# A transformer layer on eight cores: a new order of the mixer's work, and its output loaded by transposing DMAs

## The diff under test

`wl` loads each 128-token tile with a transposing DMA on the sync queue, so that `hT` holds it with the features on the partitions; `wo` reads `hT` directly, and the transposes and copies `wt` are gone. `wl` of a block asks only for the attention output of its own half of the sequence. In the order: the last attention tiles of sequence 1 (group 1, query tiles 2 and 3) move from block 5 into block 6; the loads of the second sequence's compression weights (`cl`) lie further apart; the mLSTM's row preparation (`lr1`, `lr2`) is cut into single items; the load of the second pair of chunks (`lq`) is issued earlier; in a chunk the state update (`ls`) stands ahead of the output's squares (`le`); in block 0 a matmul pair starts one tile earlier.

```diff
--- before.py
+++ after.py
@@ -262,13 +262,11 @@
                     put(0, "sq", 0, t)
                 if 1 <= t < 9:
                     put(0, "hn", "sq", 0, t - 1)
-                if t >= 6 and early:
+                if t >= 5 and early:
                     uv(k, *early.pop(0)[1:])
             put(0, "const1")
         elif ff == "f2":
             for t in range(11):
-                if t < 8:
-                    put(0.45, "wt", k, t)
                 if t < 3:
                     put(0, "xin", k, 5 + t)
                 if 1 <= t < 9:
@@ -375,15 +373,18 @@
     put(1, "ll", s)
     put(0, "lq", s, 0)
     put(6, "gap", s)
-    put(8, "lr1", s)
-    put(16, "lr2", s)
+    for n in range(3):
+        put(3, "lr1", s, n)
+    for n in range(5):
+        put(3.5, "lr2", s, n)
     put(4, "lr3", s)
+    put(0, "lq", s, 1)
     put(0, "lv", s, 0)
     put(0, "lv", s, 1)
     put(6, "gap", s)
     put(3, "la", s, 0)
     for c in range(16):
-        if c % 2 == 0 and c < 14:
+        if c % 2 == 0 and 0 < c < 14:
             put(0, "lq", s, c // 2 + 1)
         if c < 14:
             put(0, "lv", s, c + 2)
@@ -392,9 +393,9 @@
         if c:
             put(1.5, "lf", s, c - 1)
         put(2.5, "lb", s, c)
-        put(1.5, "le", s, c)
         if c < 15:
             put(1.5, "ls", s, c)
+        put(1.5, "le", s, c)
     put(3, "gap", s)
     put(1.5, "lf", s, 15)
     for g in range(2):
@@ -476,7 +477,7 @@
     dense, marks = dense_items()
     plain = [it for _, it in dense]
     e0 = before_us(dense, marks[("kv", 3)], 45.0)
-    e1 = before_us(dense, marks[("in", 6)], 30.0)
+    e1 = before_us(dense, marks[("in", 6)], 38.0)
     order = []
     at = 0
     for n in range(5):
@@ -488,11 +489,14 @@
     order += merged(dense, marks[("uv", 2)], e0, mixer_items(0)) + [("wl", 4)]
     at = e0
     for n in range(5):
-        order += [("cl", 1, n)] + plain[at:at + 2]
-        at += 2
+        order += plain[at:e0 + 6 + 3 * n] + [("cl", 1, n)]
+        at = e0 + 6 + 3 * n
     order += plain[at:marks[("kv", 3)]]
     order += merged(dense, marks[("kv", 3)], marks[("in", 4)], compress_items(1))
-    order += merged(dense, marks[("in", 4)], e1, mixer_items(1)) + plain[e1:]
+    late = mixer_items(1)
+    half = 1 + [it for _, it in late].index(("no", 1, 1, 1))
+    e2 = before_us(dense, marks[("in", 7)], 35.0)
+    order += merged(dense, marks[("in", 4)], e1, late[:half]) + merged(dense, e1, e2, late[half:]) + plain[e2:]
     return order
 
 
@@ -806,19 +810,14 @@
                                     rhs=wt[:, kk, 0:24], start=(kk == 0), stop=(kk == 7))
             ins.then_inc(S("pg").sem, S("pg").mark(k))
 
-        def wt_(k, t):
-            e.wait_ge(S(f"mt{t // 2}"), k)
-            bk = fbank(("wt", k, t), (S("mc"), k, t))[:, :].bitcast(BF16)
-            transposes(bk, hT[:, t, :, :].rearrange("p k i -> p (k i)"), "wt", (k, t))
-
         def wo(k, t):
-            e.wait_ge(S("mc"), k, t)
+            e.wait_ge(S(f"mt{t // 2}"), k, t // 2 * 2 + 1)
             wsb = w2b if k == 4 else h2T
             e.wait_ge(S("wout1" if k == 4 else "wout2"))
             for half in range(2):
                 bk = fbank(("wo", k, t, half), (S("woa"), k, t, half))
                 for kk in range(8):
-                    ins = pe.matmul(bk[:, :], lhsT=stg[t % 4][:, kk * 128:(kk + 1) * 128],
+                    ins = pe.matmul(bk[:, :], lhsT=hT[:, t, kk, :],
                                     rhs=wsb[:, kk, half * 512:(half + 1) * 512], start=(kk == 0), stop=(kk == 7))
                 ins.then_inc(S("wo").sem, S("wo").mark(k, t, half))
 
...
@@ -1148,17 +1145,6 @@
             act.activation(out=qpre[n % 2][:, 3:1027], in_=cacc[:], func=AF.Tanh).then_inc(
                 S("ct").sem, S("ct").mark(k, name, grp))
 
-        def wt_(k, t):
-            e.wait_ge(S("wt"), k, t)
-            if t >= 4:
-                e.wait_ge(S("wo"), k, t - 4, 1)
-            elif k > 4:
-                e.wait_ge(S("wo"), k - 1, 4 + t, 1)
-            else:
-                e.wait_ge(S(f"st{t}"), *last_stage(3, t))
-            act.copy(out=stg[t % 4][:], in_=fbanks.get(("wt", k, t))[:, :].bitcast(BF16)).then_inc(
-                S("mc").sem, S("mc").mark(k, t))
-
         def ch(s, kvi, hc):
             e.wait_ge(S("cbias"), 1)
             for g in range(2):
@@ -1182,17 +1168,21 @@
                     act.mul(out=Rg[g][0:127, 33:97], in_=bk[0:127, 0:64], mul=0.5).then_inc(
                         S("kc").sem, S("kc").mark(s, kvi, g))
 
-        def lr1(s):
-            if s == 0:
-                e.wait_ge(S("c_sp"), 7)
-                e.wait_ge(S("nbf"))
-            e.wait_ge(S("ll"), s, 1)
-            act.activation(out=rowI[:], in_=rowI[:], func=AF.Identity, bias=b_i[:, 0:1], scale=1.0)
-            act.activation(out=rowN[:], in_=rowN[:], func=AF.Exp, bias=nb_f[:, 0:1], scale=-1.0).then_inc(
-                S("lnf").sem, S("lnf").mark(s, 0))
-            e.wait_ge(S("lnf"), s, 0)
-            act.activation(out=rowN[:], in_=rowN[:], func=AF.Ln, bias=1.0, scale=1.0).then_inc(
-                S("lnf").sem, S("lnf").mark(s, 1))
+        def lr1(s, n):
+            if n == 0:
+                if s == 0:
+                    e.wait_ge(S("c_sp"), 7)
+                    e.wait_ge(S("nbf"))
+                e.wait_ge(S("ll"), s, 1)
+                act.activation(out=rowN[:], in_=rowN[:], func=AF.Exp, bias=nb_f[:, 0:1], scale=-1.0).then_inc(
+                    S("lnf").sem, S("lnf").mark(s, 0))
+            elif n == 1:
+                e.wait_ge(S("lnf"), s, 0)
+                act.activation(out=rowN[:], in_=rowN[:], func=AF.Ln, bias=1.0, scale=1.0).then_inc(
+                    S("lnf").sem, S("lnf").mark(s, 1))
+            else:
+                act.activation(out=rowI[:], in_=rowI[:], func=AF.Identity, bias=b_i[:, 0:1], scale=1.0).then_inc(
+                    S("lnf").sem, S("lnf").mark(s, 2))
 
         def lr3(s):
             e.wait_ge(S("ltx"), s)
...
@@ -1441,22 +1429,28 @@
-        def lr2(s):
-            e.wait_ge(S("lnf"), s, 1)
-            dve.tensor_tensor_scan(out=rowA[:], data0=rowN[:], data1=rowN[:], initial=0.0, op0=ALU.add,
-                                   op1=ALU.max).then_inc(S("row").sem, S("row").mark(s, 1))
...
+        def lr2(s, n):
+            if n == 0:
+                e.wait_ge(S("lnf"), s, 1)
+                dve.tensor_tensor_scan(out=rowA[:], data0=rowN[:], data1=rowN[:], initial=0.0, op0=ALU.add,
+                                       op1=ALU.max).then_inc(S("row").sem, S("row").mark(s, 1))
+            elif n == 1:
+                e.wait_ge(S("row"), s, 1)
+                e.wait_ge(S("lnf"), s, 2)
...
@@ -1925,14 +1919,13 @@
         def wl(k):
             s, b = BLK[k][1:]
             e.wait_ge(S("v"), k - 1, 21, 1)
-            e.wait_ge(S("nso"), s, 1, 3)
+            e.wait_ge(S("nso"), s, 1, 2 * b + 1)
             e.wait_ge(S("lso0"), s, 14)
             e.wait_ge(S("lso1"), s, 15)
-            for n in range(4):
-                r0 = b * 1024 + n * 256
-                sp.dma_start(out=hT[:, 2 * n:2 * n + 2, :, :].rearrange("p t k i -> p t (k i)"),
-                             in_=mix_d[s][r0:r0 + 256, :].rearrange("(t p) c -> p t c", p=128)).then_inc(
-                                 S(f"mt{n}").sem, S(f"mt{n}").mark16(k))
+            for t in range(8):
+                r0 = b * 1024 + t * 128
+                sp.dma_start_transpose(out=hT[:, t, :, :], in_=mix_d[s][r0:r0 + 128, :]).then_inc(
+                    S(f"mt{t // 2}").sem, S(f"mt{t // 2}").mark16(k, t))
 
         def ll(s):
             e.wait_ge(S("kc"), s, 1, 1)
```

More of the change, by code:

```diff
@@ L1017, in pe_program @@
                 pg(*it[1:])
-            elif kind == "wt":
-                wt_(*it[1:])
             elif kind == "wo":
@@ L1442, in ch @@
                                          op1=ALU.add).then_inc(S("hid").sem, S("hid").mark(*key))
-        def lr2(s):
-            e.wait_ge(S("lnf"), s, 1)
-            dve.tensor_tensor_scan(out=rowA[:], data0=rowN[:], data1=rowN[:], initial=0.0, op0=ALU.add,
-                                   op1=ALU.max).then_inc(S("row").sem, S("row").mark(s, 1))
[L1448 to L1459, removed]
+        def lr2(s, n):
[6 more added lines that the diff above has]
+                e.wait_ge(S("lnf"), s, 2)
+                dve.tensor_tensor(out=rowI[:], in0=rowI[:], in1=rowA[:], op=ALU.add).then_inc(
+                    S("row").sem, S("row").mark(s, 2))
+            elif n == 2:
+                e.wait_ge(S("row"), s, 2)
+                dve.tensor_tensor_scan(out=rowN[:], data0=rowI[:], data1=rowI[:], initial=0.0, op0=ALU.max,
+                                       op1=ALU.max).then_inc(S("row").sem, S("row").mark(s, 3))
+            elif n == 3:
+                e.wait_ge(S("row"), s, 3)
+                dve.tensor_scalar(out=rowN[:], in0=rowN[:], scalar1=-1.0, scalar2=None, op0=ALU.mult).then_inc(
+                    S("row").sem, S("row").mark(s, 4))
+            else:
```

(3 more changed lines are left out.)

## The computation

```python
x = x + 0.5 * swiglu(rmsnorm(x, ffn1_norm[l]), ffn1_w1[l], ffn1_w3[l], ffn1_w2[l])
h = rmsnorm(x, mix_norm[l])
x = x + hybrid_mixer(h, w_in[l], ...)
x = x + 0.5 * swiglu(rmsnorm(x, ffn2_norm[l]), ffn2_w1[l], ffn2_w3[l], ffn2_w2[l])
...
return rmsnorm(x, final_norm)

def hybrid_mixer(h, w_in, ..., w_out):
    proj = h @ w_in
    ...
    hm = mlstm_chunkwise(heads(mq), heads(mk), heads(mv), mi + ml_b_i, mf + ml_b_f)
    hm = head_rmsnorm(hm, ml_gn) * jax.nn.sigmoid(heads(mo).astype(jnp.float32))
    ...
    hn = native_sparse_attention(nq, kc, vc, ks, vs, kw, vw, ng, ...)
    return jnp.concatenate([hm, hn], axis=-1) @ w_out
```

## Baseline

| | before |
|---|---|
| median time of 3 runs | 3328.44 us (3325.44 to 3516.0) |
| the profiled execution, its own time | 3357.74 us |
| its span on the slowest core | 3356.2 us |
| busy, of that span: TensorE, VectorE, ScalarE, GpSimd | 3029.8, 1592.6, 1239.3, 487.2 us |
| share of the chain of waits: TensorE, VectorE, DMA, ScalarE | 72%, 8%, 6%, 5% |
| output matmuls of the feed-forward parts (line 765) | 2816, 651.6 us busy |
| TensorE's granted clock, mean of the core | 0.953 |

### Its profile

One profiled execution on the slowest core, in us unless ns is written; L12 is line 12 of the kernel. 1 busy time (PEld: TensorE's weight loads), 2 busy tenths in 40 slices (PEclk: granted clock), 3 DMA queues, 4 the chain that ended last, 5 costly groups with the idle time before them and its releaser, 6 DMA issues.

```text
span 3356.2 us, 58827 instructions; the slowest of 8 cores (3317.5 to 3356.2 us)
## 1 busy us (share of the span) xinstructions
PE 3029.8 (90%) x19016; PEld 1517.2 (45%) x19016; DVE 1592.6 (47%) x3163; ACT 1239.3 (37%) x2599; POOL 487.2 (15%) x987
## 2 busy tenths in 40 slices
PE   6999899987989987999996787888898989999999
PEld 3444554454544454544453543344444444444444
DVE  3334634564674455344454366544444435435435
ACT  3003421234332566534462342335653544113211
POOL 1001110101111212111120121111211111001000
PEclk8888999998999999999998898999999999999999
DMA  8336684563454463423268445413532326247342
GB/s 167 63 56 150 138 132 76 140 144 79 101 106 73 96 142 88 80 53 59 51 160 158 96 88 116 88 32 67 158 61 49 58 35 177 51 76 177 81 76 76
DMA packets 217511, 324.95 MB, mean 97 GB/s; under 512 B 57516, under 2 KB 133932, under 8 KB 217200
## 3 DMA queue, kind: packets, MB, share of 16 engines
q0 software_dynamic: 76928, 179.58, 32.6%
q1 hardware_dynamic: 140288, 141.61, 14.3%
HBM read 433.07 MB, written 67.63 MB: 149 GB/s over the span
## 4 chain that ended last, share of the span: by engine, by line
PE 72%; DVE 8%; issue 6%; DMA 6%; ACT 5%; POOL 1%; DVEq 0%; SPq 0%; ACTq 0%; POOLq 0%
PE bank L745 18%; PE bank L765 16%; PE bank L754 16%; PE bank L780 5%; PE bank L975 4%; PE bank L994 3%; PE bank L794 3%; PE bank L821 2%; ACT ptn L1261 2%; PE bank L729 1%; DMA wr<-w_proj 1%; DMA mq<-stg 1%; DMA xs<-x 1%; DVE xs L1353 1%; DMA k4b<-mk 1%
## 5 line engine op out<-in xcount | busy, mean ns | idle before, releaser
L745 PE MATMUL bank<-hT,wr 128*128 128x512 bf16 x2816 | 694.0, 391 | 13.9 <-DVE aT L1342 12.0
L754 PE MATMUL bank<-hT,wr 128*128 128x512 bf16 x2816 | 690.3, 390 | 7.9 <-DVE th L1327 7.8
L765 PE MATMUL bank<-w2b,aT 128*128 128x512 bf16 x2816 | 651.6, 390 | 4.5 <-DVE xs L1353 4.3
L1261 ACT ACTIVATE ptn<-bank 128x512 bf16<-128x512 f32 (+3 forms) x1088 | 467.2, 498 | 371.7 <-PE bank L975 322.7
L1095 ACT ACTIVATE th<-bank 128x512 f32<-128x512 f32 x352 | 210.1, 597 | 1014.7 <-PE bank L745 1008.6
L1327 DVE SCALAR_TENSOR_TENSOR th<-th,bank 128x512 f32<-128x512 f32 x352 | 241.9, 687 | 652.2 <-ACT th L1095 652.1
L1353 DVE SCALAR_TENSOR_TENSOR xs<-bank,xs 128x512 f32<-128x512 f32 x384 | 262.5, 689 | 355.8 <-PE bank L765 353.7
L765 PEld LDWEIGHTS bank<-w2b,aT 128*128 128x128 bf16 x2816 | 275.7, 100 | 340.4 <-issue 73.9
L745 PEld LDWEIGHTS bank<-hT,wr 128*128 128x128 bf16 x2816 | 270.9, 100 | 337.3 <-issue 86.6
L754 PEld LDWEIGHTS bank<-hT,wr 128*128 128x128 bf16 x2816 | 271.4, 100 | 333.1 <-issue 79.6
L1342 DVE TENSOR_TENSOR aT<-th,bank 128x512 bf16<-128x512 f32 x352 | 241.6, 686 | 199.9 <-PE bank L754 197.6
(11 more groups left out here) (181 smaller groups left out, 2458.9 us busy)
## 6 DMA issues: line engine op xcount, KB each, us to landing
wr<-ffn_w POOLq DMA_DIRECT2D x176, 512.0 KB, 5.8
xs<-x SPq DMA_DIRECT2D x64, 512.0 KB, 7.2
w2b<-ffn_w POOLq DMA_DIRECT2D x16, 2048.0 KB, 17.7
wr<-w_proj POOLq DMA_DIRECT2D x52, 512.0 KB, 5.5
x<-xs SPq DMA_DIRECT2D x32, 512.0 KB, 3.5
out<-xs SPq DMA_DIRECT2D x32, 512.0 KB, 7.2
w2b<-ffn_w POOLq DMA_DIRECT2D x8, 1536.0 KB, 11.4
hT<-mix SPq DMA_DIRECT2D x16, 512.0 KB, 8.0
```

The lines of the kernel that those rows point to most:

```text
L745: ins = pe.matmul(bu[:, :].rearrange("p (t i) -> p t i", t=4), lhsT=wt[:, 0, kk, :], rhs=hT[:, 4 * tg:4 * tg + 4, kk, :], start=(kk == 0), ...
L754: ins = pe.matmul(bv[:, :].rearrange("p (t i) -> p t i", t=4), lhsT=wt[:, 1, kk, :], rhs=hT[:, 4 * tg:4 * tg + 4, kk, :], start=(kk == 0), ...
L765: ins = pe.matmul(by[:, :], lhsT=aT[:, f, t * 128:(t + 1) * 128], rhs=w2b[:, f, half * 512:(half + 1) * 512], start=(f == 0), stop=(f == l ...
L1261: act.activation(out=ptn[n % 3][:, half, c0:c1], in_=mbanks.get(("nqk", u, half))[:, c0:c1], func=AF.Exp, scale=SC_N).then_inc(S("nex").se ...
```

## Forecast, written ahead of the run

The prediction took TensorE to bound the kernel, with 72% of the chain of waits. Terms of 53.5, 20 and 17 us summed to 90 us; less 30%, about 63 us gained: 3265 us, range 3190 to 3350.

## On the chip

New time over old: 0.9865, so faster.

| | before | after |
|---|---|---|
| undisturbed executions, us | 3325.4, 3328.4 | 3277.8, 3279.7, 3284.5, 3286.0 |
| ratio, with its 95% interval | 1 | 0.9865 (0.9839 to 0.9891) |
| the profiled execution's own time, us | 3357.7 | 3284.5 |

Executions in which one die ran at a lower clock than the other are left out of every comparison here, and since two cores of the profiled execution of before, the slowest among them, had a granted clock of 0.81 and 0.82 between 30 and 315 us where the other six had 0.98 to 0.99, the gain is not to be read from the two spans (3356.2 and 3282.9 us). 0.9865 of 3328.4 is 3284 us: 45 us less, where 63 less had been forecast.

The account below looks back on a forecast made before the run.

Parts of the forecast that it names:

- the price of the transposing load: Loads of mixer output: no row prices them; at the plain rate, 8.0 us per two tiles, all eight arrive in time.
- the strongest way to a slower kernel: Sync queue: transposing DMAs of 16 us per tile leave 80 us bare in three blocks, 3505 us; slower by over 2%: 0.09.
- The transposes on TensorE (20 us): The 256 transposes of the mixer's output, 77 ns each, go: together 20 us of TensorE.
- the wait for their copies (7.8 us): The copy to stg that held up a TensorE transpose for 7.8 us disappears.
- The 18.8 us for a projection weight: Compression weights issued further apart, between projection weights: TensorE's single 18.8 us wait should mostly go.
- The 14.1 us for Cb: State copy put ahead of the squares on ScalarE, against 14.1 us of waits for Cb.
- The 12.8 us for keys: Second query and key load issued earlier, against the 12.8 us wait for keys.
- The spread of the mixer over three blocks: Second sequence's mixer gets more dense work to hide waits: a third of 52.6 us waiting for exponentials, 17 us.
- The deduction of 30%: Taken off the 90 us sum, because TensorE runs in order and a removed wait often returns at the next producer.

## Looking back

### Why the prediction was right in direction and wrong in its terms

Forecast were 3265 us, 63 less, in a range of 3190 to 3350, with faster by over 2% as the single likeliest class (0.46). Measured were 45 us less, a ratio of 0.9865: the direction held and the range holds the time, but the gain stayed within 2%. That the sum came as near as it did is luck: most of its terms were too large, one was four times too small, and the load that it put at nothing cost 32 us.

The main cause of the outcome: the changes of order alone are worth 2.3% (with the transposing load undone the ratio was 0.977), most of it by the spread of the second sequence's mixer over three blocks (65 us; with it undone the changed kernel took a ratio of 1.006), and the transposing load gives 1% of that back, 32 us. Most of the loss is one stop. Block 4's eight transposing DMAs hold the sync queue for 33.5 us while the compression weights are being loaded, the stores of the projections wait behind them, the four tiles of stg in which projections wait for their store stay full, and TensorE stands still for 30.4 us. With this one load moved behind most of those stores the stop was gone and the kernel took 3260 us, 24 less; part of the 30 came back as 7 us in the next stretch, because the load of the mLSTM's gates then stood behind the moved DMAs.

The step that failed is the price of the transposing load, which the sum put at nothing. The prediction took the landing time of the plain load (8.0 us for two tiles), set it against the 22 us of output matmuls that cover it, and concluded that the eight tiles arrive in time. They do: no long wait of TensorE is for them, and over the whole run a transposing tile lands in 5.3 us in the median, as a plain one of the same size does (5.5 us), though block 4's eight took 12.9. What costs is the queue. An issue holds it for 1.42 us in the median and up to 10.3 us, against 0.43 us for a plain one, and what stands behind comes late: the kernel with eight plain DMAs in the same places, which leaves the transposition out, took 3254.5 us, a ratio of 0.9765. And block 4's load is not under the output matmuls at all: it stands among the stores of block 3's projections. The prediction did name transposing DMAs one after another in the queue that also carries the x tiles and stores as the strongest way to a slower kernel, but priced that by when the tiles come, not by what stands behind them.

The Trainium skill, page "DMA: Bandwidth & Descriptors", section "Issuing engines are not separate DMA queues", says that the sequencer's time to initiate a DMA is usually small relative to the DMA itself. For the plain tiles the trace agrees (0.43 of 5.5 us); for the transposing ones it does not (1.42 of 5.3 us; block 4's eight held the queue for 33.5 us and landed in 12.9 us each in the median), and there the measurement decides. The page "Advanced Engine Details and Errata", section "X-Bar Transpose (TRN2)", has transposing DMAs as fast as regular ones; by the median landing over the run the trace agrees (5.3 and 5.5 us), by the time in the queue it does not (ahead of blocks 5 to 7 12.8 to 14.2 us for eight, 4.0 to 4.3 for eight plain ones), and of the queue the section says nothing.

The other terms of the sum, one by one:

- The transposes on TensorE (20 us) and the wait for their copies (7.8 us) did go, but they were worth little. With plain loads and no transposition anywhere the kernel took 3254.5 us; with plain loads and the transposes on TensorE it took 3254.5 and 3257.6 us, 3 us more at most. Even a transposition without any price would hardly have beaten the one on TensorE by the kernel's time, which is the slowest core's. The median of the eight cores' spans is 9 us lower without the transposes (3238.6 and 3247.5 us): between block 5's and block 7's output projection 15 us are saved, and some 5 are lost before block 3's projections, where the two kernels do the same work and the cores of one kernel lie up to 20 us apart.
- The 18.8 us for a projection weight: with the order alone a wait of 9.3 us is left on the slowest core, so about half went. In the changed kernel none is left, but there TensorE stood in the same stretch for stg.
- The 14.1 us for Cb, the copy of the mLSTM's state: down to 1.8, but the same instructions then waited for Dw, the exponentials of the same chunk, 17.1 us where it had been 7.0. Of 21.1 us 18.9 are left, so the term was worth 2 us in the changed kernel, not 14. With the transposing load undone 11.2 us were left (3.6 and 7.6), so that there it was worth 10.
- The 12.8 us for keys: not touched, 16.3 us after. The wait is not for the second pair of chunks, whose load was moved, but for a later one, at 2035 us before and at 1968 us after. That load took 32 us to land (29.5 before), issued some 16 us behind 2 MB of weights for the second feed-forward part and the output weights. The prediction took the tile's name for the tile's use.
- The spread of the mixer over three blocks: counted as a third of one wait, 17 us. It is the main source of the gain. With it undone in the changed kernel the ratio was 1.006 against 0.9865, 65 us. The term was mis-sized by a factor of four: it was read from one wait (exponentials: 52.6 us before, 41.9 after). With the spread several of the mixer's waits are shorter than without it (exponentials 41.9 and 54.5 us, masks 22.8 and 27.5), though not all, and TensorE also does the same matmuls in less time. From block 4's output projection to the end TensorE was idle 136 us with the spread and 167 us without, and busy 1303 and 1338 us. In the first of the four stretches it was idle for 74 and 95 us, at a mean granted clock of 0.93 and 0.91; how much of the shorter busy time the clock explains is not shown.

The deduction of 30% for waits that return at the next producer was right in kind (Dw for Cb). Its size is not borne out: the terms other than the spread fell some 54 to 62 us short of their 73.5, the spread exceeded its 17 us by 48, and that these nearly cancel is luck.

The loss also depends on the order. In the old order the transposing load alone cost 0.41% (0.21 to 0.62), 14 us, and not 32; the intervals of the two losses overlap a little, but the stretches agree with the times. From block 3's projections to block 4's output projection TensorE already stopped 18.8 us for a projection weight; the stop for stg of 34.3 us took its place, and the stretch grew by 5 us only. The new order had freed the stretch (135.3 us with plain loads, 155.5 before), and the transposing load filled it again (157.2 us).

Two things stay open. One is what makes the issues slow: eight held the queue for 33.5 us beside the compression weights, 23.6 us when moved behind them, and 12.8 to 14.2 us ahead of the later blocks, and eight plain DMAs were not run beside those weights. The other is the entry of block 7 (44 us with the transposing load, 34 without): how much is the place in the queue, and how much the slow DMAs themselves. With one transposing DMA at a time between the stores and loads 8.2 of 14.2 us of waiting were left; the long wait there was for an x tile that had been issued in good order and took 16.1 us to land. The ratio, 0.9875, had too wide an interval (0.9805 to 0.9944) to tell.

### What to carry to other kernels

A DMA has two prices, the time to landing and the time for which it holds its queue; for a form of DMA that the profile does not yet hold, ask first what stands behind it in the queue, above all stores that free a ring. Put such loads where nothing urgent follows. And when work with many dependent steps is merged into dense work, the price of a tighter merge is not the one wait that stands highest in the table: spreading it gave 65 us here, where a third of that row, 17 us, had been forecast, and half of it was not in any wait but in shorter busy time.

### What the runs showed of the hardware

A transposing DMA of a 128x1024 bf16 tile held the sync queue 1.42 us in the median, a plain one of the same tile 0.43 us; eight in a row ahead of blocks 5 to 7 took 12.8 to 14.2 us and 4.0 to 4.3 us. Issued while the compression weights were being loaded, eight transposing ones took 33.5 us, one of them 10.3, and landed in 12.9 us in the median; moved behind those weights they took 23.6 us. Over the whole run they landed no later in the median than plain ones (5.3 and 5.5 us). The page's packets say what is different on the way: 246,949 packets after against 217,511 before for the same 325 MB, 33,536 more of them under 512 B (33,280 more than with the eight plain tiles). That the small packets are why it suffers beside other traffic is an inference that no run here tests.

In the Trainium skill, "DMA: Bandwidth & Descriptors", section "Queues, rings and completion order", a DMA engine takes turns between its queues packet by packet; that would fit, and no run here shows it.
